# Prompt sparse attention of one decoder layer: units of both key groups in place of single heads, outputs kept feature-major

### What is the reference?

```python
def nsa_attend(q, gates, qpos, kc, vc, cend, fetch, nsel, kw, vw, kwpos):
    ...
    s = jnp.einsum('btgrd,bngd->bgrtn', qg, kc).astype(jnp.float32) * scale
    p_c = masked_softmax(s, cend[None, :] <= qpos[:, None])
    o_c = jnp.einsum('bgrtn,bngd->btgrd', p_c.astype(vc.dtype), vc)
    ...
    s = jnp.einsum('btgrd,bgtksd->bgrtks', qr, ks).astype(jnp.float32) * scale
    p_s = masked_softmax(s, smask[:, :, None], axis=(-2, -1))
    o_s = jnp.einsum('bgrtks,bgtksd->btgrd', p_s.astype(vs.dtype), vs)
    ...
    s = jnp.einsum('btgrd,bkgd->bgrtk', qr, kw).astype(jnp.float32) * scale
    p_w = masked_softmax(s, wmask)
    o_w = jnp.einsum('bgrtk,bkgd->btgrd', p_w.astype(vw.dtype), vw)
    g = jax.nn.sigmoid(gates.astype(jnp.float32)).reshape(B, Tq, NSA_KV, NSA_GROUP, 3, 1)
    o = g[..., 0, :] * o_c + g[..., 1, :] * o_s + g[..., 2, :] * o_w
    ...
        xp = xp + jnp.concatenate([rmsnorm(o_nsa, nsa_out_norm[l]), o_hg], axis=-1) @ w_out[l]
```

### What was edited?

A step is now a unit: one token tile, one head index, one branch, with the heads of both key groups side by side. The two score products of a unit use 64 rows each, rows 0 to 63 for group 0 and 64 to 127 for group 1, from the queries as they lie; the copy and the zero padding are gone. Probabilities are multiplied by gate over denominator in SBUF, two operations on VectorE for each unit (`probs_scaled`), before they are transposed; compressed probabilities are scaled once. The values become the weights (128 x 64, one half of the output's partitions for each group) and the transposed probabilities the moving operand, and all branches add up in PSUM, feature-major; `mix_branches` becomes one copy for each token tile (`rows_out`). Scores run three units ahead, VectorE takes one maximum between a unit's maximum and its scaling, and ScalarE exponentiates a unit ahead of copying. The outputs are normalized feature-major: squares on ScalarE, a sum with ones on TensorE, scaling on VectorE; only the 32 sample tokens are transposed, after the first half of hq. The rows of w_out come in a matching order, in three loads for each chunk.

```diff
-    heads = [(i, g, r) for i in range(QT) for g in range(NG) for r in range(NR)]
+    units = [(i, r, s) for i in range(QT) for r in range(NR) for s in range(2)]
     item("S", 0)
     item("kvc", 1, 1)
     item("S", 1)
-    for n in range(len(heads)):
+    item("S", 2)
+    for n in range(len(units)):
         if n % 8 == 0:
             item("PTc", n // 8)
         item("PT", n)
-        if n + 2 < len(heads):
-            item("S", n + 2)
+        if n + 3 < len(units):
+            item("S", n + 3)
...
         for rd in range(2):
-            if n in (SMS_AT, IMP_AT):
-                item("sms" if n == SMS_AT else "imp", rd)
+            if n in (SMS_AT + rd, IMP_AT + rd):
+                item("sms" if n == SMS_AT + rd else "imp", rd)
...
+            if (c, n) == ("hf", 0):
+                item("nsum")
+            if (c, n) == ("hq", 0):
+                item("nT")
...
-    for f in range(4):
-        item("nT", f)
...
-    hold = [("h",) + x for x in CGROUPS] + [("o", i, g) for i in range(QT) for g in range(NG)]
+    hold = [("h",) + x for x in CGROUPS] + [("o", i) for i in range(QT)]
...
-        otok = take("nsa", 5 * NSAW).rearrange("p (t n) -> p t n", t=5)
+        ONT = take("nsa", 5 * NSAW)[:, 0:NR * TOK].rearrange("p (r t) -> p r t", r=NR)
...
-        qr0 = XKA[:, 0:NR * SEQ].rearrange("p (r t) -> p r t", r=NR)
...
             def score(n):
-                i, g, r = heads[n]
-                if n == 0:
-                    pe.wait_ge(sem("q0_copied"), 1)
-                if r == 0 and i == 0:
-                    pe.wait_ge(sem("q_padded"), g + 1)
+                i, r, s = units[n]
                 ps = open_item(("S", n))
-                for s in range(2):
-                    last = mm(ps[:, s * 512:s * 512 + (i + 1) * P], (qrT if g else qr0)[:, r, i * P:(i + 1) * P],
-                              kT[:, s, 0:(i + 1) * P], start=True, stop=True)
+                for g in range(NG):
+                    rows = slice(g * HD, (g + 1) * HD)
+                    last = mm(ps[:, g * 512:g * 512 + (i + 1) * P], qrT[rows, r, i * P:(i + 1) * P],
+                              kT[rows, s, 0:(i + 1) * P], start=True, stop=True)
                 last.then_inc(psum_full, 1)
 
             def probs_t(n):
-                i = heads[n][0]
+                i = units[n][0]
                 ps = open_item(("PT", n))
-                evac(pe, ("S", n))
-                for s in range(2):
+                pe.wait_ge(sem("probs_scaled"), n + 1)
+                for g in range(NG):
                     for k in range(i + 1):
-                        at = (s * (i + 1) + k) * P
-                        last = tr(ps[:, at:at + P], Pb[:, n % 2, s * 512 + k * P:s * 512 + (k + 1) * P], ident)
+                        at = (g * (i + 1) + k) * P
+                        last = tr(ps[:, at:at + P], Pb[:, n % 2, g * 512 + k * P:g * 512 + (k + 1) * P], ident)
                 last.then_inc(psum_full, 1)
 
             def weigh(n):
 
-                i, g, r = heads[n]
-                if r == 0:
-                    open_hold(("o", i, g))
-                if r == 0 and g == 0:
+                i, r, s = units[n]
+                if r == 0 and s == 0:
+                    pe.wait_ge(hold_free, hold[("o", i)] - (1 if i else 0))
                     evac(pe, ("PTc", i))
                 evac(pe, ("PT", n))
-                o = HOLD[:, r * 3 * HD:(r + 1) * 3 * HD].rearrange("p (b d) -> p b d", b=3)
-                hh = g * NR + r
-                mm(o[:, 0], PTc[0:NPB, i % 2, hh * P:(hh + 1) * P], vc[0:NPB, 8, g * HD:(g + 1) * HD],
-                   start=True, stop=True)
-                for s in range(2):
-                    for k in range(i + 1):
-                        at = (s * (i + 1) + k) * P
-                        last = mm(o[:, 1 + s], PTb[:, n % 2, at:at + P], vtok[:, k, s, g * HD:(g + 1) * HD],
-                                  start=(k == 0), stop=(k == i))
-                if r == NR - 1:
+                at = i % 2 * 512 + r * P
+                if s == 0:
+                    for g in range(NG):
+                        hh = g * NR + r
+                        mm(HOLD[g * HD:(g + 1) * HD, at:at + P], vc[0:NPB, 8, g * HD:(g + 1) * HD],
+                           PTc[0:NPB, i % 2, hh * P:(hh + 1) * P], start=True, stop=False)
+                for k in range(i + 1):
+                    for g in range(NG):
+                        pt = (g * (i + 1) + k) * P
+                        last = mm(HOLD[g * HD:(g + 1) * HD, at:at + P], vtok[:, k, s, g * HD:(g + 1) * HD],
+                                  PTb[:, n % 2, pt:pt + P], start=False, stop=(s == 1 and k == i))
+                if r == NR - 1 and s:
                     last.then_inc(hold_full, 1)
 
...
             score(0)
             cmp_out(1, 1)
             score(1)
-            for n in range(len(heads)):
-                i = heads[n][0]
+            score(2)
+            for n in range(len(units)):
+                i = units[n][0]
                 if n % 8 == 0:
                     ps = open_item(("PTc", i))
                     pe.wait_ge(sem("cmp_probs"), 1)
@@ -917,14 +920,14 @@
                                   cP[:, (hh * QT + i) * NPB:(hh * QT + i + 1) * NPB], ident)
                     last.then_inc(psum_full, 1)
                 probs_t(n)
-                if n + 2 < len(heads):
-                    score(n + 2)
-                if n in (SMS_AT, IMP_AT):
-                    for rd in range(2):
-                        sample_compressed(rd) if n == SMS_AT else sample_importance(rd)
+                if n + 3 < len(units):
+                    score(n + 3)
+                for rd in range(2):
+                    if n in (SMS_AT + rd, IMP_AT + rd):
+                        sample_compressed(rd) if n == SMS_AT + rd else sample_importance(rd)
                 if n:
                     weigh(n - 1)
-            weigh(len(heads) - 1)
+            weigh(len(units) - 1)
...
                     feature_major(c, n)
+                    if (c, n) == ("hf", 0):
+                        ps = open_item(("nsum",))
+                        pe.wait_ge(sem("nsa_sum"), 1)
+                        mm(ps[:, 0:SEQ], ones[:, :], SQN[:, 0:SEQ], start=True, stop=True).then_inc(psum_full, 1)
+                    if (c, n) == ("hq", 0):
+                        ps = open_item(("nT",))
+                        pe.wait_ge(sem("smp_normed"), 1)
+                        for r in range(NR):
+                            last = tr(ps[:, r * NSMP:(r + 1) * NSMP], orow[:, r * P:(r + 1) * P],
+                                      ident[0:NSMP, 0:NSMP])
+                        last.then_inc(psum_full, 1)
...
-            pe.wait_ge(sem("nsa_normed"), 1)
-            for f in range(4):
-                ps = open_item(("nT", f))
-                for tt in range(QT + 1):
-                    at, n = token_tiles(tt)
-                    last = tr(ps[:, at:at + n], otok[0:n, tt, f * P:(f + 1) * P], ident[0:n, 0:n])
-                last.then_inc(psum_full, 1)
...
-            act.wait_ge(hold_full, hold[("h", 1, 0)] + 1)
-            fn(qr0[0:HD], qrT[0:HD, :, 0:SEQ], COPY).then_inc(sem("q0_copied"), 1)
...
             def exps(n):
-                i, g, r = heads[n]
+                i, r, s = units[n]
                 act.wait_ge(sem("row_max"), n + 1)
                 ps, L = slot(("S", n)), (i + 1) * P
-                for s in range(2):
-                    at = (g * NR + r) * 3 + 1 + s
-                    ins = fn(Pb[:, n % 2, s * 512:s * 512 + L], ps[:, s * 512:s * 512 + L], EXP,
-                             bias=snm[:, 2 * (n % 2) + s:2 * (n % 2) + s + 1], scale=SCALE,
-                             accum_out=DEN[:, i, at:at + 1])
-                    if s:
+                for g in range(NG):
+                    at, x = (g * NR + r) * 3 + 1 + s, 2 * (n % 2) + g
+                    ins = fn(Pb[:, n % 2, g * 512:g * 512 + L], ps[:, g * 512:g * 512 + L], EXP,
+                             bias=snm[:, x:x + 1], scale=SCALE, accum_out=DEN[:, i, at:at + 1])
+                    if g:
                         ins.then_inc(freed(("S", n)), 1)
                     else:
                         step(ins)
 
             exps(0)
             exps(1)
-            for n in range(len(heads)):
-                i = heads[n][0]
+            for n in range(len(units)):
+                i = units[n][0]
+                if n + 2 < len(units):
+                    full(act, ("PT", n))
+                    exps(n + 2)
                 if n % 8 == 0:
                     copy_out(("PTc", i), PTc[0:NPB, i % 2, :], slot(("PTc", i))[0:NPB, :])
                 w = 2 * (i + 1) * P
                 copy_out(("PT", n), PTb[:, n % 2, 0:w], slot(("PT", n))[:, 0:w])
-                if n + 2 < len(heads):
-                    exps(n + 2)
-                if n == SMS_AT:
-                    for rd in range(2):
+                for rd in range(2):
...
```

(166 more changed lines are left out.)

### Where does the old version spend its time?

One profiled execution on the slowest core, in us unless ns is written; L12 is line 12 of the kernel. 1 busy time (PEld: TensorE's weight loads), 2 busy tenths in 40 slices (PEclk: granted clock), 3 DMA queues, 4 the chain that ended last, 5 costly groups with the idle time before them and its releaser, 6 DMA issues.

```text
span 1316.2 us, 20797 instructions
## 1 busy us (share of the span) xinstructions
PE 1223.8 (93%) x9072; PEld 1101.0 (84%) x9072; DVE 552.4 (42%) x733; ACT 460.5 (35%) x765; POOL 355.3 (27%) x224
## 2 busy tenths in 40 slices
PE   6998799799979899897989999799999999999998
PEld 4997354677759899787988988498999999999998
DVE  4121121565453327656654044167444544532222
ACT  5223553654443323322135233214333334331111
POOL 0232110310022335022401320043343434434441
PEclk9997999899999899768999999899999999999999
DMA  5242330320071434101365334322332233222221
GB/s 192 80 124 68 109 113 0 120 73 1 3 255 36 133 98 153 64 9 35 126 247 176 122 133 176 140 65 66 96 97 80 81 97 97 67 86 89 89 89 69
DMA packets 91258, 130.15 MB, mean 99 GB/s; under 512 B 6536, under 2 KB 78592, under 8 KB 88864
## 3 DMA queue, kind: packets, MB, share of 16 engines
q1 hardware_dynamic: 83312, 101.71, 23.5%
q0 software_dynamic: 7856, 27.11, 6.1%
HBM read 120.38 MB, written 12.59 MB: 101 GB/s over the span
## 4 chain that ended last, share of the span: by engine, by line
PE 82%; DVE 8%; ACT 6%; DMA 2%; issue 2%; SPq 0%; POOL 0%; DVEq 0%; ACTq 0%
PE ring L676 46%; PE ring L650 6%; PE hold L784 5%; PE ring L852 3%; PE ring L1069 2%; PE hold L881 2%; PE ring L660 1%; PE ring L863 1%; PE ring L1263 1%; ACT arena L1532 1%; PE ring L1244 1%; PE ring L759 1%; ACT weight_hi L1419 1%; DVE weight_lo L578 1%; DMA w_ring<-in_ca_wk 1%
## 5 line engine op out<-in xcount | busy, mean ns | idle before, releaser
L578 POOL TENSOR_TENSOR weight_lo<-w_ring,weight_hi 128x1024 fp32r<-128x1024 f32 (+1 forms) x108 | 263.8, 2443 | 537.8 <-ACT weight_hi L1419 537.8
L676 PE MATMUL ring<-operand_hi,weight_hi 128*128 128x272 f32 (+1 forms) x1296 | 273.8, 293 | 15.0 <-DVE arena L2340 5.1
L1419 ACT ACTIVATE weight_hi<-w_ring 128x1024 fp32r<-128x1024 f32 (+1 forms) x135 | 140.3, 1040 | 418.8 <-PE ring L676 354.3
L676 PE MATMUL ring<-operand_hi,weight_lo 128*128 128x272 f32 (+1 forms) x1296 | 271.7, 291 | 0.0
L676 PE MATMUL ring<-operand_lo,weight_hi 128*128 128x272 f32 (+1 forms) x1296 | 271.3, 291 | 0.0
L676 PEld LDWEIGHTS ring<-operand_hi,weight_hi 128*128 128x128 f32 (+1 forms) x1296 | 206.8, 191 | 19.4 <-issue 10.8
L676 PEld LDWEIGHTS ring<-operand_hi,weight_lo 128*128 128x128 f32 (+1 forms) x1296 | 206.4, 191 | 0.4
L676 PEld LDWEIGHTS ring<-operand_lo,weight_hi 128*128 128x128 f32 (+1 forms) x1296 | 205.6, 190 | 0.4
L1399 ACT ACTIVATE arena<-ring 128x1024 f32<-128x1024 f32 (+9 forms) x100 | 71.3, 719 | 136.3 <-PE ring L676 57.3
L784 PE MATMUL hold<-arena,w_ring 128*128 128x504 f32 (+1 forms) x192 | 81.8, 536 | 12.6 <-ACT arena L1532 7.5
L676 PE MATMUL ring<-hidden_hi,weight_lo 128*128 128x272 f32 x352 | 72.9, 288 | 0.0
(11 more groups left out here) (374 smaller groups left out, 1967.2 us busy)
## 6 DMA issues: line engine op xcount, KB each, us to landing
w_ring<-in_w_in SPq DMA_DIRECT2D x13, 1024.0 KB, 5.3
w_ring<-in_ffn_w_gate SPq DMA_DIRECT2D x11, 1024.0 KB, 5.3
w_ring<-in_ffn_w_up SPq DMA_DIRECT2D x11, 1024.0 KB, 5.2
w_ring<-in_ffn_w_down SPq DMA_DIRECT2D x8, 1024.0 KB, 5.3
arena<-in_cache_mem_k SPq DMA_DIRECT2D x6, 1024.0 KB, 7.0
arena<-in_cache_mem_v SPq DMA_DIRECT2D x6, 1024.0 KB, 9.0
w_ring<-in_w_out SPq DMA_DIRECT2D x4, 1024.0 KB, 6.5
w_ring<-in_ca_wk SPq DMA_DIRECT2D x4, 1024.0 KB, 8.0
```

The lines of the kernel that those rows point to most:

```text
L578: self.ops.tensor_tensor(half_of(WL, self.x, kk, cols), w, half_of(WH, self.x, kk, cols).bitcast(F32), ALU.subtract).then_inc(sem("weights ...
L676: last = mm(ps[0:cols, hf * 512:hf * 512 + HALF], half_of((WH, WL)[pw], x, KT, cols)[:, i, :], (xh, xl)[px][:, k, hf * HALF:(hf + 1) * HAL ...
L1419: fn(half_of(WH, y, kk, cols), w, COPY).then_inc(sem("weights_hi"), 1)
```

### How fast was the old version?

| what | value |
|---|---|
| median of 3 runs | 1318.36 us (1314.51 to 1319.34) |
| profiled execution, its span | 1318.05 us, 1316.2 us |
| busy over the span: PE, DVE, ACT, POOL | 93%, 42%, 35%, 27% |
| 232.80 to 256.00 us (most of the first token tile): PE, DVE, ACT busy, granted clock | 17.73, 13.65, 13.88 us, 0.78 |
| 256.00 to 285.00 us | 27.32, 17.45, 17.41 us, 1.00 |
| 285.00 to 318.00 us | 32.85, 18.60, 16.72 us, 0.95 |
| 318.00 to 360.00 us (rest of the last tile) | 41.06, 19.05, 19.34 us, 0.96 |
| DVE waits for PE scores, 232.8 to 360 us | 43.6 us, 23 times |
| ACT waits for DVE maxima, 232.8 to 360 us | 47.4 us, 28 times |
| copy of the queries on ACT (L1565), first score on PE | from 230.82 for 1.90 us, at 232.77 us |
| PE idle ahead of the second half of the hq products | ends at 439.63 us |
| widening ahead of the last score level on DVE ends; the level's scores start on PE | 537.7, 542.14 us |

### What was expected?

The attention's pace was to pass from TensorE to VectorE, about 3.3 us a unit in the last tile. Savings of 23, 3, 2, 1 and 3 us, less about 2, made 30: 1288 us, range 1273 to 1310.

### What happened to the run time?

Run time stayed within half a per cent, down by 0.49%.

The changed kernel took 1311.43 us (median of 20 runs, 1302.7 to 1314.97) against 1318.85 us for the kernel before on the same chip (20 runs, 1310.58 to 1328.32): a ratio of 0.9951, 95% interval 0.9932 to 0.9969. The profiled executions, one of each, show spans of 1310.5 us after and 1316.2 us before.

What follows compares the result with a forecast made beforehand.

Steps and rivals of the forecast that it cites:

- The price of a unit: Attention, last token tile: a unit takes about 3.3 us at VectorE's pace, 1.5 us less than before.
- the multiplication by eight: Attention: eight units a tile, each saving 1.5, 1.0, 0.4 and nothing from last tile to first: 23 us.
- the way to the other side: Attention: TensorE waits more, its clock falls; at half clock units take 6 to 7 us, kernel near 1330; slower 0.08.
- The mixing of branches: Attention: eight mixings of two large operations each become four copies, saving 3 us.
- The first tile: Attention, first token tile: the shorter units save nothing.
- The small terms: Around the attention: query copy 2 us, shorter normalization 1, transposes 3 saved; norm's sum and longer chains take back about 2.
- The missing query copy: Ahead of the first score: dropping the query copy saves 2 us.
- The stretch with the norm: Ahead of the second half of hq: the shorter normalization saves 1 us.
- the stretch ahead of the last score level: Ahead of the last score level: transposes no longer needed there save 3 us.

### Why was the prediction wrong?

The prediction was 1288 us, from a sum of 30 us, mostly eight times a shorter step in each of the last three token tiles. The time was 1311.43 us, 0.5% below the kernel before (ratio 0.9951, 0.9932 to 0.9969). What held and what failed:

- **The price of a unit held, and was even put too high.** The forecast said that the two key groups would run side by side on TensorE and that a unit of the last tile would take 3.3 us, with VectorE as its pace, where a head took 4.9. In the changed kernel, where nothing stands between units and the clock is full, values take 1.03 us instead of 1.93 and scores 1.06 instead of 1.72. The maxima follow each other by 2.9 us in the last tile, 2.5 in the third and 2.1 in the second, where heads followed by 4.9, 3.8 and 2.7: 2.0, 1.3 and 0.6 us less, forecast 1.5, 1.0 and 0.4. The Trainium skill, "TensorEngine Tiling (Array Packing)", under Theoretical Speedup, gives up to 2x for dimensions of at most 64. The trace agrees, with 1.9x for the values and 1.6x for the scores.
- **The step that failed is the multiplication by eight, the term of 23 us.** It took each tile as eight steady steps, and let what lies between them cost as before. Beyond eight steady steps the last three tiles took 13.8 us in the kernel before and 42.7 us in the changed one, and that took back 29 of the 31 us that the shorter steps saved. Seven items stand between the units in the ring of three PSUM slots after the first tile has begun: the transposed compressed probabilities of the later tiles (3) and the sample tokens' items (4). With scores two heads ahead, as before, they hardly cost a wait for exponentials (0.7 us of TensorE's waits). With scores three ahead the ring has no slack: after such an item the next score takes the slot of a score whose exponentials wait for the transposes just issued, and the loop through three engines runs once without overlap. TensorE's scores waited for exponentials eight times, 15.4 us (six times behind these items, once behind the first tile's own compressed probabilities, once at the start), and a step of 2.1 to 2.9 us became 4.4 to 7.7 us at those places.
- **That is the main cause of the small gain, and it was shown by taking the items away.** The kernel before took 1314.6 us on the chip of these runs. With the compressed probabilities transposed ahead of the first score the kernel took 1301.7 us (ratio 0.989, 0.9834 to 0.9946; the changed kernel's 0.9932 to 0.9969 just touches it). With the sample items moved behind the attention it took 1299.86 us (0.9869, 0.9816 to 0.9921), and with both, and products whose result is not used ("filler") on TensorE in the first tile to raise the clock, 1289.86 us (0.9789, 0.9736 to 0.9842), where scores waited for exponentials once. The attention was then 96.1 us long instead of 126.2, the last three tiles took 12.7 us beyond their steady steps, and the kernel was 24.7 us below the one before, of the forecast's 30. Why an item costs so much is read from the order of the ring and the trace; a kernel of units with scores two ahead was not run. That the removed items were behind most of the lost gain is what the runs show.
- **The clock was named as the way to the other side, and it was a second, smaller cause of open size.** TensorE's granted clock was 0.51 from 235 to 277 us where it had been 0.89, and 0.52 from 310 to 324 us where it had been 0.88. In the traces it cost 5 us in the second tile: 25.6 us at 1.2 GHz, 20.6 at 2.4 GHz with filler in the first tile alone. In time this filler was worth 2 us by the ratios (0.9935, 0.9909 to 0.9962, against 0.9951), which the intervals do not tell from none; in its one trace the attention was 118.2 us long, 8 less. With filler in every tile the clock was 1.00 from 245 us on and the kernel took 1318.15 us, the filler's own work included. So the clock alone is not seen to explain the lost gain; the forecast's extreme, half clock for the whole attention and 1330 us, did not come. Some of the clock's cost may be in the gains above: with the sample items moved the clock was 1.00 from 285 to 318 us and 0.99 from there to 345.
- **The mixing of branches** was put at 3 us saved. Its work went, but VectorE then waited 12.0 us for the last value products of a tile ahead of its copy. That the copy stands there is not the main cost: moved two units later it left the ratio at 0.9942 (0.9912 to 0.9972), against 0.9951.
- **The first tile** was put at no change. It got longer by 3.3 us (23.2 after 19.9), and stayed at 23.0 in the kernel of 1289.86 us; why was not tried.
- **The small terms.** The missing query copy, forecast 2, is worth 0.7 us at the first maximum; in the trace the maxima start 2.6 us earlier, but 1.95 us of that arose ahead of the copy, in work that the change leaves alone (that work begins at 227.32 us in the changed kernel, and between 226.83 and 229.65 us in five other kernels with the same code up to there). The stretch with the norm, forecast 1, got 1.9 us shorter, and the stretch ahead of the last score level, forecast 3, 4.5 without the transposes. With the attention 1.5 us longer and the sample stage 2.5, which was not looked into, the traces so place about 3 us of the gain; the ratio gives 6.5 (4 to 9 by its interval), and where the rest lies stays open.

### What carries over to other kernels?

A steady step multiplied by its count is not the time of a stage: list what stands between the steps in a shared ring and ask, for the new look-ahead, whose release each slot then waits for. In this kernel a look-ahead that just fits the ring lost its overlap at nearly every item inserted into it, and moving the items ahead of the loop or behind it brought 8 and 11 us. When products shrink to half-array tiles, read the granted clock of the stretch before and after, and try what it costs with filler in few places, so that the filler's own work counts little. Before a few microseconds between two traces are put down to a change, see whether they are already there ahead of the changed code.

### What was not expected of the hardware?

Two kernels with the same number and lengths of filler products on TensorE (products whose result is not used, ahead of every unit) differed by these products' rows alone: with 128 rows the granted clock was 1.00 from 245 to 360 us and the kernel took 1318.15 us, with 64 rows it was 0.50 from 245 to 330 us and the kernel took 1369.56 us, though TensorE's rows show it at work for 32.00 of 32 us from 245 to 277 us. Also, one VectorE operation on 128x2 in the changed kernel's first tile took 2.34 us where its like took 0.17, while GpSimd worked on a weight split; the kernel before had the same at 1.92 us.
